# Half of the w_down pieces of the first chunk cast on GpSimd instead of VectorE, and the casts placed two down-product steps later

**Profiler page.** How to read it: one execution, slowest core, us unless ns; L and a number is a source line. 1 busy time by engine, 2 the same in 40 slices (tenths; PEclk the granted TensorE clock), 3 DMA queues, 4 the chain that set the end, 5 groups by cost and what they waited for, 6 DMA issues and landing times.

```text
span 2911.2 us, 50905 instructions; the slowest of 8 cores (2901.8 to 2911.2 us)
## 1 busy us (share of the span) xinstructions
PE 2753.5 (95%) x15296; PEld 1315.5 (45%) x15296; DVE 1811.9 (62%) x3886; ACT 1359.0 (47%) x2234; POOL 385.8 (13%) x746
## 2 busy tenths in 40 slices
PE   3469899999999999999999999999999999999997
PEld 1234344444444444444444444444444444444443
DVE  2656756667565766756576675657667565766653
ACT  4355343544545354454535445453544545354442
POOL 0121210202011020201202020120202002020201
PEclk9779999999999999999999999999999999999999
DMA  8989855554545554454555545455554545555354
GB/s 287 321 268 327 253 172 167 163 156 141 178 139 180 167 163 156 143 178 140 179 166 164 155 143 177 142 177 166 166 151 143 177 146 174 166 167 159 119 152 140
DMA packets 201610, 511.55 MB, mean 176 GB/s; under 512 B 26048, under 2 KB 35264, under 8 KB 201344
## 3 DMA queue, kind: packets, MB, share of 16 engines
q1 hardware_dynamic: 177024, 421.52, 48.0%
q0 software_dynamic: 24320, 86.78, 8.1%
HBM read 443.45 MB, written 55.57 MB: 171 GB/s over the span
## 4 chain that ended last, share of the span: by engine, by line
PE 87%; DMA 5%; issue 3%; ACT 2%; DVE 2%; SPq 0%; POOL 0%; DVEq 0%; ACTq 0%; POOLq 0%
PE ps L644 20%; PE ps L660 20%; PE ps L680 19%; PE ps L553 15%; PE ps L626 7%; DMA sb_fT<-ada_w_l 2%; PE ps L530 2%; PE ps L586 1%; DMA sb_wdn<-wdn_bf 1%; PE ps L601 1%; PE ps L563 1%; ACT sb_hTm L735 1%; DVE sb_a1b L1035 1%; PE ps L609 0%; DMA ws_bf<-sb_wsi 0%
## 5 line engine op out<-in xcount | busy, mean ns | idle before, releaser
L680 PE MATMUL ps<-sb_wdn,sb_fT 128*128 128x512 bf16 x2816 | 676.0, 380 | 1.8 <-DMA sb_wdn<-wdn_bf 1.5
L644 PE MATMUL ps<-sb_hTf,sb_wsu 128*128 128x512 bf16 x2816 | 665.1, 380 | 8.6 <-DVE sb_a1b L1035 5.4
L660 PE MATMUL ps<-sb_hTf,sb_wsu 128*128 128x512 bf16 x2816 | 662.6, 379 | 0.0
L1025 DVE SCALAR_TENSOR_TENSOR sb_a1b<-ps,sb_pack,sb_a1b 128x511 f32<-128x511 f32 x352 | 263.1, 748 | 423.6 <-ACT sb_a1b L799 423.4
L553 PE MATMUL ps<-sb_hTm,sb_wsi 128*128 128x512 bf16 x2176 | 503.1, 381 | 8.2 <-ACT sb_wsi L714 4.4
L660 PEld LDWEIGHTS ps<-sb_hTf,sb_wsu 128*128 128x128 bf16 x2816 | 275.5, 98 | 332.3
L644 PEld LDWEIGHTS ps<-sb_hTf,sb_wsu 128*128 128x128 bf16 x2816 | 271.7, 98 | 324.3 <-issue 15.4
L680 PEld LDWEIGHTS ps<-sb_wdn,sb_fT 128*128 128x128 bf16 x2816 | 257.8, 98 | 300.8 <-issue 35.5
L799 ACT ACTIVATE sb_a1b<-ps,sb_pack 128x512 f32<-128x512 f32 x352 | 271.3, 771 | 198.1 <-PE ps L644 196.8
L553 PEld LDWEIGHTS ps<-sb_hTm,sb_wsi 128*128 128x128 bf16 x2176 | 213.4, 98 | 267.9 <-issue 13.5
L695 ACT ACTIVATE sb_junk<-sb_xin 128x1024 bf16<-128x1024 f32 x192 | 202.3, 1054 | 204.4 <-DVE sb_xin L1009 162.5
(11 more groups left out here) (127 smaller groups left out, 2569.8 us busy)
## 6 DMA issues: line engine op xcount, KB each, us to landing
sb_wsu<-wup_bf SPq DMA_DIRECT2D x660, 256.0 KB, 3.0
sb_wdn<-wdn_bf SPq DMA_DIRECT2D x150, 512.0 KB, 3.7
sb_wsi<-ws_bf SPq DMA_DIRECT2D x135, 512.0 KB, 3.8
out<-sb_xin POOLq DMA_DIRECT2D x64, 512.0 KB, 3.9
sb_xin<-x POOLq DMA_DIRECT2D x52, 512.0 KB, 7.5
sb_xin<-w_up_l SPq DMA_DIRECT2D x24, 512.0 KB, 9.5
wup_bf<-sb_wsu POOLq DMA_DIRECT2D x44, 256.0 KB, 7.3
sb_xin<-w_down_l SPq DMA_DIRECT2D x22, 512.0 KB, 6.8
```

The source lines that it names most:

```text
L644: ins = e.matmul(ps[t % 2][:, :], lhsT=wsu[n % NWU][:, 0, kc, :], rhs=hTf[:, kc, :], start=kc == 0, stop=kc == 7)
L660: ins = e.matmul(ps[2 + j % 2][:, :], lhsT=wsu[n % NWU][:, 1, kc, :], rhs=hTf[:, kc, :], start=kc == 0, stop=kc == 7)
L680: ins = e.matmul(ps[tt][:, :], lhsT=fT[:, j, tt * 128:(tt + 1) * 128], rhs=wdn[w % NWD][:, j - DB[b][0], :], start=j == 0, stop=j == NJ - 1)
L1025: e.scalar_tensor_tensor(out=a[:, 1:T], in0=gate[:, 0:T - 1], scalar=fw[:, j, 1:2], in1=a[:, 1:T], op0=ALU.mult, op1=ALU.add).then_inc(dv_ ...
```

**Starting point.**

| | before |
|---|---|
| median of 3 runs | 2921.7 us |
| lowest and highest | 2917.59 us, 3450.88 us |
| the profiled execution | 2912.84 us, span of its slowest core 2911.2 us |
| spans of the 8 cores | 2901.8 to 2911.2 us |
| granted TensorE clock, by core | 0.981 to 0.984 |
| busy share of the span | PE 95%, DVE 62%, ACT 47%, POOL 13% |

**Reference program.**

```python
def reference(x, c, positions, ada_w, ada_b, norm1_g, w_in, ..., w_up, ffn_conv_w,
              ffn_conv_b, w_down, final_norm_g):
    c_act = jax.nn.silu(c)
    mod = c_act @ ada_w[l] + ada_b[l]
    sh1, sc1, g1, sh2, sc2, g2 = [m[:, None, :] for m in jnp.split(mod, N_MOD, axis=-1)]
    ...                                  # mixer: x = x + g1 * (y @ w_o)
    h = rms_norm(x, norm2_g[l]) * (1.0 + sc2) + sh2
    u = h @ w_up[l]                                   # 1024 -> 2 * 2816
    gate, val = u[..., :D_FF], u[..., D_FF:]
    f = jax.nn.silu(causal_dwconv3(gate, ffn_conv_w[l], ffn_conv_b[l])) * val
    x = x + g2 * (f @ w_down[l])                      # 2816 -> 1024
    return rms_norm(x, final_norm_g)
```

**Modification.** The second half (`h == 1`) of each block of `w_down` that has two pieces is cast by GpSimd: 10 of 22 pieces. GpSimd casts it at the same place of `ORDER`, and then stores the block. From block 3 on the pieces stand at down step 4 (w - 3) + 5 where they stood at 4 (w - 3) + 3, for all engines.

```diff
-CASTER = ["ac" if kind in ("ada", "in", "up") and h == 0 else "dv" for kind, i, k, h in PIECES]
+CASTER = ["ac" if kind in ("ada", "in", "up") and h == 0 else "gp" if kind == "dn" and h == 1 else "dv"
+          for kind, i, k, h in PIECES]
...
     for w in range(NWD, 2 * NB):
-        at["dn", 4 * (w - NWD) + 3] = [FIRST["dn"] + w]
+        at["dn", 4 * (w - NWD) + 5] = [FIRST["dn"] + w]
...
-        cast_done = {name: sem("cast_" + name) for name in ("ac", "dv")}
+        cast_done = {name: sem("cast_" + name) for name in ("ac", "dv", "gp")}
...
+        def cast_down(e, q, p):
+
+            kind, i, k, h = PIECES[p]
+            q.wait_ge(dv_gb, 4)
+            ph = i // NB
+            e.tensor_tensor(out=wdn[i % NWD][:, 2 * h:2 * h + 2, :],
+                            in0=stg[STAGE[p]].rearrange("p (j n) -> p j n", n=512),
+                            in1=g_b[1][:, ph * 512:(ph + 1) * 512].unsqueeze(1).broadcast_to([128, 2, 512]),
+                            op=ALU.mult).then_inc(cast_done[CASTER[p]], 1)
...
                         else:
-                            q.wait_ge(dv_gb, 4)
-                            ph = i // NB
-                            e.tensor_tensor(out=wdn[i % NWD][:, 2 * h:2 * h + 2, :],
-                                            in0=src.rearrange("p (j n) -> p j n", n=512),
-                                            in1=g_b[1][:, ph * 512:(ph + 1) * 512].unsqueeze(1).broadcast_to(
-                                                [128, 2, 512]), op=ALU.mult).then_inc(cast_done["dv"], 1)
+                            cast_down(e, q, t)
...
                 if kind == "pc":
                     what, i, _, h = PIECES[t]
+                    if CASTER[t] == "gp":
+                        staged(q, t)
+                        cast_down(e, q, t)
                     if what == "up":
```

**Forecast.** The prediction took TensorE's idle time in the first chunk's down product, 18.6 us at most, to bound the gain; undisturbed runs of about 2919 to 2920 us less 6 us recovered gave 2914 us, range 2903 to 2925 us.

**Outcome.** The edit hardly moved the run time (-0.43%).

| | before | after |
|---|---|---|
| median of 6 runs | 2922.24 us | 2909.66 us |
| lowest and highest | 2917.59, 3454.49 us | 2906.03, 3174.64 us |
| ratio to before, 95% interval | | 0.9957 (0.9944 to 0.9971) |
| spans of the 8 cores | 2901.8 to 2911.2 us | 2890.9 to 2904.7 us |
| first to last start of a down matmul of the first chunk, mean of 8 cores | 82.2 us | 71.7 us |

What follows compares the result with a forecast made beforehand.

Steps and rivals of the forecast that it cites:

- one of its two sources: First chunk's down product, VectorE: 10 casts (12.2 us) taken away, and most of 12.8 us of standing removed by later place.
- Only the first chunk's down product can give anything: Change acts only there, 311 to 392 us of a 2911 us span, where TensorE idles 18.6 us.
- The change takes 10 casts, 12.2 us, from VectorE: First chunk's down product: VectorE, busy 56.3 of 81 us with 22 casts of 1.22 us, loses 12.2 us of work.
- the way to the other side: GpSimd's casts far longer or slowing VectorE's two-input instructions, late roots holding TensorE; 1 us harm per cast: about 2930 us.
- About 6 us, two thirds of the two large waits: First chunk's down product: about 6 us recovered of TensorE's two large waits for VectorE, 8.9 us together.
- The standing of 12.8 us: VectorE at its queue's head until TensorE releases the next cast's buffer; the later place should take most of it.
- What counts for the end is only what TensorE idles: First chunk's down product: gain limited to TensorE's idle time, 18.6 us at most, part of it attention-chain latency.
- GpSimd at twice VectorE's time: GpSimd's casts in the stretch: estimated 2.4 us each against VectorE's 1.22 us, 24 us beside 17.6 us of present work.
- Roots of the norms later by up to 2.4 us: First chunk's down product: GpSimd's roots for the norms come up to 2.4 us later because of its casts.
- No new wait of size from the seven steps between the later cast and its use: Cast at step 4(w-3)+5 has seven steps of 1.7 us, some 12 us, before TensorE reads it; no sizeable new wait.

**Why the prediction of 2914 us came out in its range, and which of its steps failed.**

The prediction was 2914 us, in a range of 2903 to 2925 us; the kernel took 2909.66 us. The sign was right. The gain was put at 6 us, half of the 12.6 us that the ratio gives (8.5 to 16.4 us), and one of its two sources gave nothing. The two errors ran against each other, and the range was wide beside the gain, so that the number fell in it is in part luck.

"The stage" below is the down product of the first chunk, from the first to the last start of its matmuls, as the mean of the eight cores.

**Only the first chunk's down product can give anything: right.** TensorE idled 18.6 of 81 us there on core 0. The stage went from 82.2 to 71.7 us. What it gave reached the end one for one, as was forecast: from the end of the stage to the end of the span the mean core took 2512.3 us before and 2512.4 us after. The mean span fell by 8.1 us and not by 10.5 us, as the stage began 2.3 us later.

**The main cause of the gain: the later place in VectorE's order.** Each cast must wait until TensorE has left the buffer. At the old place VectorE came to the cast too early, stood 12.7 to 14.3 us in sum with all of the attention's work behind it, and only then cast, for 2.36 us a block, before it turned to what TensorE needed. With the later place alone, and all casts on VectorE, the kernel took 0.9950 of the time before (0.9935 to 0.9964), the stage was 69.5 us, and the standing 0.3 to 0.5 us. With the later place for the loads and stores only, and VectorE's order as it was, the kernel took 1.0006 (0.9977 to 1.0034), and the stage 83.1 us.

**"The change takes 10 casts, 12.2 us, from VectorE": failed.** The instructions went, the time did not. VectorE was busy 1810.9 us before and 1811.9 us after, in the mean of the cores. While GpSimd casts, VectorE's instructions with two tensors in SBUF stand still, and so do full-sized ones with one: an operation on 22 elements took 2.35 us where it had taken 0.18 us, and a change of type of 128x512, with one input, took 2.09 us where it had taken 0.42 us. In sum the stretching was 12.7 us on each core. With GpSimd's casts alone, at the old place, the kernel took 0.9997 of the time before (0.9987 to 1.0006). The prediction named a slowing of two-input instructions as the way to the other side, and still counted the 12.2 us in full.

**"About 6 us, two thirds of the two large waits": too small.** These were TensorE's waits of 4.7 us for the normed rows that it transposes and of 4.2 us for the sum of squares. With the later place alone the first fell to 0.3 us. The second did not fall (5.7 us on core 0), since it lies behind the casts of the first three blocks, which have not moved. What fell beside the first were smaller waits for VectorE that the forecast left out: 2.4 and 1.7 us in front of the output projection went to nothing, 2.2 us for the attention's output to 0.5 us, 3.3 us for the masked scores to 1.0 us. The standing of 12.8 us had been seen in the rows, but the price was sought in the two longest waits rather than in the casts that follow the standing. When the casts of blocks 3 to 11 were shrunk to almost nothing, at the old place, and VectorE stood as long as ever (15.6 to 16.6 us), the stage was already 8.7 us shorter. The remaining 4 us are put down to the standing by itself, as an estimate from the difference of 12.7 us (the later place alone) and 8.7 us.

**"What counts for the end is only what TensorE idles": nearly right.** Within the stage TensorE's idle time fell from 17.9 to 8.6 us, in the mean of the cores. It was also granted the lower of its two clock levels (1.2 GHz) for less time: 10.2 us of the stage before, 7.2 us after, and 6.0 us with the later place alone. At half speed, that is an estimated 1.5 us of the gain, and 2.1 us with the later place alone.

**GpSimd at twice VectorE's time: right.** It was estimated at 2.4 us and is 2.36 us. The Trainium skill gives a ratio of 1.96 for a two-input operation ("GPSIMD Engine Reference", section "Elementwise — side-by-side cycle accounting"); 2.36 to 1.22 us is 1.93 here, so the trace agrees.

**Roots of the norms later by up to 2.4 us: right in kind, too small in the worst case.** On core 1, the slowest one after, GpSimd stood 3.98 us for the load of a piece, cast for 2.34 us and stored, and only then computed the root for the attention's norm. Its timeline in the changed kernel (start, length in us):

```profile
333.32 2.34 POOL L693 TENSOR_TENSOR sb_wdn<-sb_xin,sb_gfin_b 128x1024 bf16<-128x1024 f32 x1 [3.98 <-DMA sb_xin<-w_down_l]
...
337.21 0.57 POOL L1099 TENSOR_TENSOR sb_ry_at<-sb_ss_at,sb_nhalf 128x1 f32<-128x1 f32 x1
```

VectorE, on the same core, had been waiting for that root:

```profile
337.95 0.55 DVE L1005 TENSOR_SCALAR sb_ynb<-sb_yat,sb_ry_at,sb_rcs 128x512 bf16<-128x512 f32 x1 [4.59 <-POOL sb_ry_at L1099]
```

The three cores with such waits of 1.7 us and more in sum (1, 6 and 7) had stages of 75.4, 75.4 and 72.7 us, the other five 69.3 to 71.5 us. That the late roots alone made them longer isn't shown: core 6 waited only 1.7 us for them, and the three also had 10.2 to 13.7 us at the lower clock level, where the five had 3.4 to 6.8 us. All in all, GpSimd's part of the change cost about 2 us of the stage: 71.7 us with it, 69.5 us without it, in one profiled execution of each. In the time of the kernel, 0.9957 and 0.9950 have intervals that overlap, so there the loss isn't shown.

**No new wait of size from the seven steps between the later cast and its use: right.** No wait of TensorE for a block of `w_down` is among its waits, with the later place alone or with the whole change.

**What to carry to other kernels.**

Work that has to wait for a buffer should stand in an engine's order behind the point where the buffer comes free, not at the earliest place where it may; two steps of the down product later were worth 0.5% here, with no new wait. When an in-order engine stands in front of something nobody needs soon, count both what it stands and the work that follows, since everything behind it comes late by the two. Before work goes from VectorE to GpSimd, look at what runs beside it on VectorE: here the instructions that were stretched read SBUF alone, with two inputs or with one, and those that read PSUM were not. Ten casts moved to GpSimd took 12.2 us of work off VectorE and brought 12.7 us of stretching. Each half of a change with two halves needs a run of its own to show such a thing.

**What the hardware showed that was not expected.**

A single GpSimd instruction on 128x1024 holds up a VectorE instruction however small: 22 elements took 2.35 us, and a cast that met one from its start took 3.43 us, the sum of 2.35 us and 1.22 us less what the two overlap in the records. One input in SBUF is enough for some: a change of type of 128x512 took 2.09 us in place of 0.42 us. All of this is counted as busy time of VectorE, so no list of waits shows it. The loss can exceed what was moved: with ten casts at the old place on GpSimd, VectorE's busy time rose by 3.0 us in the mean of the cores (1810.9 to 1813.9 us), though 12.2 us of its work had gone.
